# Two gate products of a recurrent unit placed one and two tiles earlier in the projection's order

### Which function is being tuned?

```python
xc = cb + sum(full[:, j:j + T] * cw[j] for j in range(CONV_W))
xblk = xc.reshape(B, T, LRU_BLOCKS, LRU_BLOCK)
r = jax.nn.sigmoid(jnp.einsum('btni,nij->btnj', xblk, wa).reshape(B, T, W) + ba)
ig = jax.nn.sigmoid(jnp.einsum('btni,nij->btnj', xblk, wx).reshape(B, T, W) + bx)
log_a = (-LRU_C * r * jax.nn.softplus(-lam)).astype(jnp.float32)
a = jnp.exp(log_a)
mult = jnp.sqrt(-jnp.expm1(2.0 * log_a))
b = mult * (ig * xc).astype(jnp.float32)
# h_t = a_t * h_(t-1) + b_t
y = h.astype(xb.dtype) * jax.nn.gelu(gb)
```

### Which lines change?

The gate products of block 1 move from behind tile 5 to behind tile 4, those of block 3 from behind tile 13 to behind tile 12. On ScalarE the sigmoids of block 3 and the tanh of blocks 2 and 3 move from behind the weights of tile 15 to behind those of tile 14, directly after the sigmoids of block 2.

```diff
@@ TensorE
                     if n == 0:
                         square_sum(0, 3 * L, KD - 1, 4)
                         pe.wait_ge(mixw_in, L * 16 + 16)
-                    elif n in (3, 5, 11, 13):
-                        lru_gates((3, 5, 11, 13).index(n))
+                    elif n in (3, 4, 11, 12):
+                        lru_gates((3, 4, 11, 12).index(n))
@@ ScalarE
                     elif n == 14:
                         act.wait_ge(lru_half, L + 1)
                         lru_sigmoids(2)
-                    elif n == 15:
                         lru_sigmoids(3)
                         lru_tanh((2, 3))
                     elif n == 16:
```

### What does the profiler show before the change?

How to read it: one execution, slowest core, us unless ns; L and a number is a source line. 1 busy time by engine, 2 the same in 40 slices (tenths; PEclk the granted TensorE clock), 3 DMA queues, 4 the chain that set the end, 5 groups by cost and what they waited for, 6 DMA issues and landing times.

```text
span 3793.6 us, 66977 instructions
## 1 busy us (share of the span) xinstructions
PE 3578.4 (94%) x25154; PEld 3247.2 (86%) x25154; DVE 2943.3 (78%) x6574; ACT 1708.3 (45%) x3141; POOL 1017.8 (27%) x776
## 2 busy tenths in 40 slices
PE   8889999998999999999998999989989899999998
PEld 8878898898989888888897879989889898888877
DVE  6865559888989799998477645698798887999983
ACT  4422313765839433333444223248567493333332
POOL 3200331222324233333241014212223242333331
PEclk9997999999999999999999979999999999999999
DMA  3200237798898899999221002477979889999971
GB/s 126 62 3 2 76 111 239 250 321 294 285 340 272 316 371 366 364 365 325 74 84 45 3 16 78 131 245 262 327 274 309 306 294 331 366 366 362 361 276 59
DMA packets 511935, 858.83 MB, mean 226 GB/s; under 512 B 37600, under 2 KB 328960, under 8 KB 510592
## 3 DMA queue, kind: packets, MB, share of 16 engines
q1 hardware_dynamic: 312160, 430.30, 32.6%
q0 software_dynamic: 92416, 336.17, 25.4%
q10 hardware_dynamic: 107040, 88.10, 6.9%
HBM read 763.53 MB, written 90.89 MB: 225 GB/s over the span
## 4 chain that ended last, share of the span: by engine, by line
PE 76%; DVE 12%; DMA 6%; ACT 2%; issue 2%; DVEq 1%; POOL 1%; ACTq 0%
PE ps L1134 28%; PE ps L1063 10%; PE ps L725 10%; DMA expert_inputs<-m 6%; PE ps L731 5%; PE ps L1066 5%; PE ps L1100 5%; DVE m L2125 2%; PE ps L862 2%; PE ps L701 1%; DVE m L2136 1%; PE ps L746 1%; PE ps L872 1%; PE ps L875 1%; DVE m L2018 1%
## 5 line engine op out<-in xcount | busy, mean ns | idle before, releaser
L1134 PE MATMUL ps<-m,m 128*128 128x512 f32 x4608 | 1063.9, 393 | 7.8 <-DVE m L2192 7.8
L1134 PEld LDWEIGHTS ps<-m,m 128*128 128x128 f32 x4608 | 866.3, 188 | 205.2 <-issue 8.4
L1063 PE MATMUL ps<-m,m 128*128 128x384 f32 x4096 | 832.6, 345 | 19.5 <-ACT m L1442 19.0
L1063 PEld LDWEIGHTS ps<-m,m 128*128 128x128 f32 x4096 | 724.2, 192 | 27.5 <-ACT m L1442 25.9
L685 POOL DMA_INDIRECT m<-in_u,m x320 | 352.8, 1103 | 1010.7 <-DVE m L2136 863.0
L685 POOL DMA_INDIRECT m<-in_v,m x320 | 363.4, 1136 | 747.8 <-DVE ps L2204 549.3
L1530 ACT ACTIVATE m<-m 128x1024 fp32r<-128x1024 f32 x256 | 271.2, 1060 | 631.2 <-PE ps L1134 630.3
L1066 PE MATMUL ps<-m,m 128*128 128x384 f32 x2048 | 454.1, 343 | 58.3 <-DVE m L2125 57.8
L725 PE MATMUL ps<-m,m 128*128 128x272 f32 x3648 | 467.9, 289 | 6.1 <-ACT m L1207 4.6
L725 PEld LDWEIGHTS ps<-m,m 128*128 128x128 f32 x3648 | 460.0, 188 | 8.8 <-issue 5.0
L1435 ACT ACTIVATE m<-m 128x512 fp32r<-128x512 f32 x512 | 318.4, 624 | 270.8 <-PE ps L1066 211.3
(11 more groups left out here) (288 smaller groups left out, 4081.7 us busy)
## 6 DMA issues: line engine op xcount, KB each, us to landing
m<-in_ut SPq DMA_DIRECT2D x512, 256.0 KB, 5.4
m<-in_v SPq DMA_DIRECT2D x256, 512.0 KB, 6.0
expert_inputs<-m ACTq DMA_DIRECT2D x256, 192.0 KB, 4.4
m<-expert_inputs SPq DMA_DIRECT2D x256, 192.0 KB, 6.1
gate_matrix<-m ACTq DMA_DIRECT2D x32, 1024.0 KB, 13.3
m<-gate_matrix SPq DMA_DIRECT2D x256, 128.0 KB, 5.0
m<-in_w_in SPq DMA_DIRECT2D x44, 512.0 KB, 3.8
m<-in_wq SPq DMA_DIRECT2D x32, 512.0 KB, 3.9
```

What stands on the lines that cost most here:

```text
L1063: mm(ps[:, j, 0:DT], uh[j][:, k, :], x_[:, k, :], start=(k == 0 and x_ is xh), stop=False)
L1134: last = mm(ps[:, 2 * t + a, :], lhs[s][:, t * BLK:(t + 1) * BLK], rhs[s][:, a * 512:(a + 1) * 512], start=(n + w == 0), stop=(n == NK - 1 ...
```

### How long did it take before?

| | us |
|---|---|
| time, median of 3 (lowest to highest) | 3801.61 (3795.37 to 3805.9) |
| the profiled execution's own time | 3795.37 |
| its span | 3793.6 |
| TensorE busy in the span | 3578.4 (94%) |
| VectorE busy | 2943.3 (78%) |
| ScalarE busy | 1708.3 (45%) |
| GpSimd busy | 1017.8 (27%) |

### What happened to the run time?

Slower: a run takes 0.85% more time than it did.

The changed kernel is slower: median 3835.45 us (3833.26 to 3844.98, 4 runs) against 3803.64 us of the kernel before (3795.37 to 3805.9, 4 runs). The ratio is 1.0085, 95% interval 1.0067 to 1.0101, that is +31.8 us by the medians and between 25.5 and 38.4 us by the interval.

The account below looks back on a forecast made before the run. The prediction took TensorE's split tiles, one every 6.1 us, to set the input projection's pace. Waits of 19.8 us over two layers plus 1 us of clock, added to 3801.6 us, gave 3822 us, range 3813 to 3832.

Parts of the forecast that it names:

- First wait, behind tile 4 for the first sigmoids: Input projection, each layer: TensorE stands still from tile 4's end at 52.87 until the first sigmoids end at 56.63, 3.8 us.
- Second wait, behind tile 12: Input projection, each layer: TensorE idles 7.3 us for the third sigmoids; gates start no earlier, tile 13's 6.1 us come on top.
- Nothing gained by moving the fourth sigmoids and the tanh forward on ScalarE: ScalarE in the projection: moving the fourth sigmoids forward saves nothing TensorE waits for.
- The same waits in both layers, and no give-back in the projection: Both projections: 9.9 us per layer, 19.8 us in all; what follows moves along. VectorE's backlog shrinking instead would give about 3805 us.
- The clock: TensorE after the longer idle: lower granted clock possible, but TensorE is full beforehand, so only 1 us, up to some 6.

### Why the direction was right and the size too small

The main cause of the slowdown: two gate products now stand in TensorE's order ahead of the sigmoids that free their banks, so in each layer TensorE waits 3.99 us behind tile 4 and 7.46 us behind tile 12 (before: 1.52 us behind tile 13). Behind each wait TensorE also works for 3.4 to 5.0 us at half its clock. The two projections take 28.2 us more, of a measured 31.8 us (3835.45 us against 3803.64 us).

- **First wait, behind tile 4 for the first sigmoids, forecast 3.8 us: right.** It measured 3.99 us in both layers. With the first sigmoids moved ahead of the end of tile 4 as well, the wait was gone, and the kernel took 3803.20 us against 3806.85 us of the kernel before. So it is the late sigmoids that cost, not the place of these gates.
- **Second wait, behind tile 12, forecast as one uncovered tile, 6.1 us: right.** The fourth gates wait for the same third sigmoids as before and start no earlier relative to tile 12; tile 13 no longer runs under that wait. It measured 7.46 - 1.52 = 5.9 us in layer 0. With the fourth gates left behind tile 13, and only the second gates moved, this wait stayed at 1.48 us.
- **Nothing gained by moving the fourth sigmoids and the tanh forward on ScalarE: right.** That half alone took 3805.31 us against 3807.46 us, TensorE's half alone 3832.26 us against the same.
- **The same waits in both layers, and no give-back in the projection: right.** The wait for VectorE at the end of the projection stayed at 1.9 us; VectorE's lag took up nothing there.
- **The clock, forecast 1 us in all: this is the step that failed.** The prediction took one fall of the clock, behind an empty stretch in a thin part of the kernel, and argued that TensorE is full ahead of these waits. But TensorE had worked without a gap for the 20 us ahead of the wait of 3.99 us in layer 0, and the granted clock still fell from 1.00 to 0.50 in it; of the two levels, 1.2 and 2.4 GHz, that is the lower. It stayed there for the gates, 4.20 us instead of 2.12 us, and for the first products of the next tile. Over the four waits TensorE worked for 5.04, 4.41, 3.41 and 3.54 us at the lower level, 16.4 us in all; half of that, an estimated 8.2 us, is lost. With the two waits filled by products that nothing reads, the granted clock read 1.00 throughout both projections, the gates took 2.19 us, and the two projections took 20.3 us more than before instead of 28.2 us. The difference, 7.9 us, is the clock's price: 2.0 us for each of the four waits on average. It lies above the forecast 1 us and above the some 6 us that the prediction allowed at most.

The forecast of 20.8 us was 19.8 us of waits, which the filled kernel's 20.3 us confirms, and 1 us of clock, which measured 7.9 us. With that term right the sum is 27.7 us and the time 3829 us, which is inside the forecast range of 3813 to 3832 us. The measured 3835.45 us lies 6 us above that: 2.0 us because the kernel before measured 3803.64 us and not the 3801.6 us that the sum started from, and some 4 us that no term explains.

The Trainium skill, in "TensorE: Matmul & The Clock Gate", section "HAM oscillation — how this bites in real kernels", describes this mechanism for waits on transfers: TensorE's clock is lowered again in the wait, so that the next stretch of work starts slowly. This trace agrees, for a wait on ScalarE's results, with gates of 4.20 us behind the wait and 2.12 us without one.

What stays open is about 3.5 us between the 28.2 us of the projections and the 31.8 us of the medians, and why the parts came out lower in the total than in the projection: +9.5 us (4 to 15) for the move of block 3 alone, where its projections lost 17.0 us, and +14 us (9 to 19) for the filled kernel, where they lost 20.3 us.

The 3.5 us may be chance. The interval of the changed kernel's loss begins at 25.5 us, and the 31.8 us were read against four executions of the kernel before with a median of 3803.64 us, and the later series has it at 3806.85 and 3807.46 us. All ten executions of the changed kernel on record have a median of 3833.87 us, and with TensorE's order alone the loss was 27 us (22 to 33).

The time outside the projections varies by as much as what is missing. The kernel before ran between 3797.77 and 3820.87 us in 33 runs of one series. The longer of these runs had the lower granted clock: the seven at 0.969 and above took 3803.7 us on average, the eleven at 0.966 and below 3814.5 us. Whether the clock or something that also lowers it made them longer is not shown. The kernel with ScalarE's half alone, whose projections and time are those of the kernel before, made its last products of the expert stage 14.6 us later in its profiled execution than the kernel before did in its own, which was a low one (3795.37 us, mean granted clock 0.971 against 0.967). No run isolated which stage takes up or gives back the rest. Each kernel's projections are read from one profiled execution. In these the waits repeat within 0.05 us, but the clock's part does not: with TensorE's order alone the projections lost 29.3 us with the same waits, and TensorE worked for 18.5 us at the lower level instead of 16.4 us.

### What carries over to other kernels?

Before moving an instruction forward in an in-order queue, look for the last producer it waits for, and compare that one's end with the end of the work it will now stand in front of: the difference is idle time that the work behind used to cover. Move the producer too, or leave both. Then add the clock: a wait of 4 us on a TensorE that was full cost another 2 us or so here, because the work behind it ran at half the clock; where such a wait could not be avoided, products that nobody reads kept the clock up and the kernel took 3821.90 us instead of 3835.45 us.

### What did the runs show of the hardware that was not expected?

- A single wait of 3.99 us behind 20 us of unbroken products was enough for the granted clock to fall to 0.50. The longer wait of 7.46 us cost no more than the short one: TensorE worked for 4.41 us at 0.50 behind it, and for 5.04 us behind the short one.
- With 0.91 and 0.99 us of idle time left behind 3.25 and 6.68 us of filling, the granted clock read 1.00 throughout both projections.
- The price of a wait is not the same each time. Behind the same wait of 3.99 us the gates took 4.20 us in layer 0 of the changed kernel, 3.88 us in layer 1, and 3.17 us in layer 0 with TensorE's order alone. There the clock fell only 1.07 us after TensorE had begun to work again. The first view shows the gates, the second the two stretches, with the granted clock at 1.00 and then 0.50:

```profile
56.92 3.17 PE L772 MATMUL ps<-m,m 128*128 128x290 f32 x8 [3.99 <-ACT m L1231]
```

```profile
56.92:57.99 1.07, 1.07 (x5) 0.85 (x6) 0.99 (x3) 0.00 (x0) 0.00 (x0) 1.00 0.14 27
57.99:61.40 3.41, 3.41 (x12) 2.82 (x11) 0.79 (x4) 0.00 (x0) 0.00 (x0) 0.50 0.49 145
```
